# A hybrid layer on eight cores: weight slots released singly, S5 states in strips, a first FFN group in halves, and two attention scores issued together

## The chip, the cores and the metric

The kernel runs on all 8 cores of one Trainium2 chip. The metric is device time in microseconds of the slowest core. Each core computes 64 of the 512 output rows and shares nothing with the others: it reads a frame of the tokens before its own and recomputes what it needs from them.

## The reference

One layer, in fp32, of width 1024 on 512 tokens. A projection of the normed input feeds four mixers, whose outputs are concatenated, projected, and followed by a gated FFN:

```python
def hybrid_layer(x, ...):
    h = rmsnorm(x, norm1_g)
    proj = h @ w_in
    o_a = gated_deltanet(a_q, a_k, a_v, a_z, a_a, a_b, ...)      # 4 heads, chunks of 64 tokens
    o_b = moba_attention(m_q, m_k, m_v)                          # 4 heads of 64
    o_c = mla_attention(c_q, c_kv, c_kr, ...)                    # 4 heads of 96
    o_d = s5_ssm(s_u, ...)                                       # 16 groups of 16 channels, 64 states
    x = x + jnp.concatenate([o_a, o_b, o_c, o_d], axis=-1) @ w_out
    h = rmsnorm(x, norm2_g)
    gate, val = jnp.split(causal_dwconv(h @ ffn_w_up, ffn_conv_w), 2, axis=-1)
    return x + (jax.nn.silu(gate) * val) @ ffn_w_down
```

With 512 tokens and blocks of 256, MoBA attends to every earlier key, so it is plain causal attention here. S5 is a linear recurrence with complex diagonal transition; its state at the start of a core's window comes from products of all earlier inputs with powers of the transition.

## The kernel before

Activations lie transposed, features on the 128 partitions, tokens along the free dimension. WIN is 66, the core's 64 tokens and 2 before them. `mm` is one matmul; `strips` (L646) splits the weights into two halves of 64 columns, which go to the two partition halves of the output. An fp32 matmul shows as two records in the trace, each with a weight load.

**The order** of all work ahead of the FFN is written out by hand in PLAN (L69 to L82): a list of steps which each engine walks, doing its own part of every step in that order. A word such as `mlavA` stands for the product on TensorE and then the copy out of PSUM on ScalarE; `mk1:1-5` are parts 1 to 4 of a tile's product, and `mk1!` its evacuation. The stretch around the scores reads

```
... glu.0 rec.0.1 rec.1.0 glu.1 score.0 rec.0.2 mlak1! rec.1.1 mlavA score.1 score.2 mlavB:0-1
rec.1.2 diag.0 rec.0.3 rec.1.3 mlavB! diag.1 rec.0.4 pt.0 rec.1.4 rec.0.5 score.3 diag.2 pt.1 rec.0.6
```

**S5 states** (step z, L891 on TensorE, L1575 on VectorE): tokens before the window are multiplied with the powers of the transition. z.0 takes four of the eight state tiles, z.1 the other four; each matmul takes both groups of a tile (128 weight columns, 32 channels in 4 blocks), so half of each output belongs to the wrong group, and VectorE multiplies with coefficients `bbd` that are zero there, and reduces. GpSimd combines the results in horner (L1768), when su is there.

**Scores** (step score, L948 on TensorE, L1264 on ScalarE, L1626 on VectorE): scores u = 0 to 3 are MoBA's heads (contraction over 64 partitions, the lower or upper half), 4 to 7 MLA's. Each is a product of 512 columns and a second matmul that adds the mask in bf16, into bank 6 or 7 by turns. VectorE takes the row maximum, ScalarE the exp, with the sum. Bank 7 is also used by S5's gate (`glu`), which ScalarE reads with a sigmoid (`glu_sig`). Score u waits for the exp of score u - 2, which had the same bank.

**Recurrence of the gated delta net** (steps rec, gws, gfin, gout, gfac, gouT): two pairs of heads, 7 states each; `late_dve` at MIXED is their gated output, `kv_ps` counts the states' products.

**FFN** (from L1003): 11 up groups of four tiles of 128 features, 6 down units. In each up group three tiles are strips and one (WHOLE, L116) is a matmul of 128 weight columns over 96 columns. h2, the input, is made by VectorE in two halves (`h2_dve`, L1649). The sum of squares for the norm is taken by a product with ones in group 1.

**Weights** come as units of 2 MB on the SP queue, in order. FFN_SLOTS (L378) names the place of each: up 3, up 4 and down 1 go over the delta net's buffers (S_GDN to S_GDN + 2), after the waits that `slot_free` (L547) gives.

## Time and profile before

| | us |
|---|---|
| median of 3 runs | 301.24 |
| the three runs | 314.12, 301.24, 298.96 |
| the profiled execution, its own time | 297.41 |
| its span, slowest core (core 5) | 295.6 |
| span of its fastest core (core 2) | 287.2 |

The profile shows one execution. The span runs from the first to the last instruction of a core; the execution's time is 1.8 us longer. A row of a timeline gives the start, the length, the engine and line, the operation with what it writes and reads, and how many; where a row ends in brackets, they give the idle time before it and what ended it. PE is TensorE's matmuls, PEld its weight loads, DVE is VectorE, ACT ScalarE, POOL GpSimd, SP the engine that issues the transfers. "issue" is idle time for which the profile shows no cause.

### The profile page before, as it was taken

The numbers are of one execution on the slowest core, as the hardware profiler recorded it, in microseconds if no ns is written. First come the engines' busy times: TensorE is split into PE (matmuls) and PEld (weight loads), VectorE is DVE, ScalarE is ACT, GpSimd is POOL, SyncE is SP. The second block draws the span as 40 slices with busy tenths as digits, with TensorE's granted clock in tenths as the row PEclk, the third lists the DMA queues.
The fourth block names the chain that finished last, engine by engine and source line by source line (L and its number), as shares of the span: only waits on it lengthen the run. The fifth ranks groups of instructions, "written<-read, shape, count | busy, mean of one in ns | idle before, by whom it ended". The sixth has DMA issues, their size and how long they took to land.

```text
span 295.6 us, 7667 instructions; the slowest of 8 cores (287.2 to 295.6 us)
## 1 busy us (share of the span) xinstructions
PE 271.7 (92%) x3320; PEld 194.1 (66%) x3320; DVE 142.2 (48%) x370; ACT 102.6 (35%) x230; POOL 60.9 (21%) x126
## 2 busy tenths in 40 slices
PE   7699899999999999999999999875998999998992
PEld 2244434458778865689888567665887778785950
DVE  1988574976136567632484565412033233414151
ACT  2622458336550000142477944311131130311132
POOL 9510079992120200007521200000000000000000
PEclk9799999988999999999999999999979999999998
DMA  6999808173000002806339999799999999996001
GB/s 180 287 334 295 292 7 221 64 151 140 14 0 9 13 20 29 270 4 176 150 106 299 304 348 295 226 286 320 319 340 310 365 321 337 335 299 222 9 2 35
DMA packets 12209, 57.17 MB, mean 193 GB/s; under 512 B 6544, under 2 KB 6800, under 8 KB 8720
## 3 DMA queue, kind: packets, MB, share of 16 engines
q1 hardware_dynamic: 12176, 56.69, 61.5%
q8 instruction: 26, 0.43, 0.6%
q14 instruction: 7, 0.06, 0.1%
HBM read 56.16 MB, written 0.52 MB: 192 GB/s over the span
## 4 chain that ended last, share of the span: by engine, by line
PE 83%; DVE 6%; ACT 5%; issue 3%; DMA 1%; SPq 0%; DVEq 0%; ACTq 0%
PE ps L644 80%; PE ps L755 2%; DVE hT L1372 1%; DMA hT<-frame 1%; ACT arena L1092 1%; DVE magz L1662 1%; PE ps L718 1%; DVE gq L1334 1%; ACT L1060 0%; ACT L1145 0%; ACT L1095 0%; ACT magz L1304 0%; DVE arena L1566 0%; DVE s5w L1410 0%; DVE mok L1649 0%
## 5 line engine op out<-in xcount | busy, mean ns | idle before, releaser
L644 PE MATMUL ps<-hT,ring 128*64 128x66 f32 (+2 forms) x432 | 69.2, 337 | 5.4 <-DVE hT L1372 3.3
L644 PEld LDWEIGHTS ps<-hT,ring 128*64 128x64 f32 (+1 forms) x432 | 33.9, 154 | 36.0 <-issue 34.1
L644 PE MATMUL ps<-mok,arena 128*64 128x66 f32 (+1 forms) x672 | 30.3, 230 | 3.1 <-issue 3.1
L644 PEld LDWEIGHTS ps<-mok,arena 128*64 128x64 f32 (+1 forms) x672 | 29.1, 145 | 5.3 <-issue 4.6
L644 PE MATMUL ps<-ring,hT 128*128 128x256 f32 x128 | 31.0, 398 | 0.3 <-ACT arena L1126 0.3
L644 PEld LDWEIGHTS ps<-ring,hT 128*128 128x128 f32 x128 | 24.8, 198 | 5.3 <-issue 1.8
L1304 ACT ACTIVATE magz<-const,vec 128x64 f32<-128x64 f32 x44 | 11.7, 336 | 42.3 <-DVE const L1656 42.3
L1656 DVE TENSOR_TENSOR const<-ps,gate 128x264 f32<-128x264 f32 x11 | 4.8, 433 | 42.7 <-PE ps L644 33.6
L1662 DVE SCALAR_TENSOR_TENSOR magz<-const,vec,magz 128x64 f32<-128x64 f32 x88 | 18.2, 280 | 13.3 <-ACT magz L1304 13.3
L644 PEld LDWEIGHTS ps<-arena 128*64 128x64 f32 (+1 forms) x444 | 21.0, 146 | 5.4 <-issue 4.2
L644 PE MATMUL ps<-arena 128*64 128x64 f32 (+1 forms) x444 | 23.7, 234 | 0.4 <-ACT arena L1242 0.2
L1067 ACT ACTIVATE arena<-ps 64x512 f32<-64x512 f32 x12 | 7.1, 591 | 18.4 <-PE ps L755 18.2
L644 PE MATMUL ps<-mix,ring 128*64 128x66 f32 x256 | 8.9, 224 | 2.1 <-issue 1.4
L1372 DVE TENSOR_SCALAR hT<-hT,n 128x512 f32<-128x512 f32 x8 | 7.9, 997 | 5.9 <-ACT arena L1080 5.9
L644 PEld LDWEIGHTS ps<-mix,ring 128*64 128x64 f32 x256 | 8.0, 138 | 3.7 <-issue 2.8
L644 PEld LDWEIGHTS ps<-mok,ring 128*64 128x64 f32 (+1 forms) x224 | 9.8, 145 | 0.8 <-issue 0.6
L644 PE MATMUL ps<-mok,ring 128*64 128x66 f32 (+1 forms) x224 | 10.0, 230 | 0.0
L644 PE MATMUL ps<-ring,gkv 128*64 128x512 f32 x40 | 9.2, 599 | 0.2 <-DVE gkv L1667 0.2
L1630 DVE TENSOR_REDUCE smx<-ps 66x1 f32<-66x512 f32 x8 | 5.5, 687 | 8.0 <-PE ps L644 7.8
L1334 DVE SCALAR_TENSOR_TENSOR gkv<-ps,vec,gkv 128x511 f32<-128x511 f32 (+2 forms) x9 | 6.7, 746 | 4.6 <-ACT gkv L1110 4.4
L644 PE MATMUL ps<-ones 128*128 128x512 f32 x10 | 7.2, 875 | 1.7 <-POOL gq L1694 1.7
L644 PEld LDWEIGHTS ps<-utok,arena 128*128 128x128 f32 x64 | 7.9, 193 | 1.2 <-issue 1.0
(302 smaller groups left out, 423.4 us busy)
## 6 DMA issues: line engine op xcount, KB each, us to landing
ring<-weights SPq DMA_DIRECT2D x11, 2048.0 KB, 15.7
arena<-weights SPq DMA_DIRECT2D x8, 2048.0 KB, 19.8
hT<-weights SPq DMA_DIRECT2D x2, 2048.0 KB, 18.6
hT<-frame SPq DMA_DIRECT2D x8, 256.0 KB, 6.1
ring<-weights SPq DMA_DIRECT2D x4, 512.0 KB, 11.1
rot<-weights SPq DMA_DIRECT2D x2, 1024.0 KB, 12.5
s5w<-weights SPq DMA_DIRECT2D x2, 1024.0 KB, 15.1
const<-constants SPq DMA_DIRECT2D x1, 1482.0 KB, 14.7
```

What stands on the lines that cost most here:

```text
L644: return pe.matmul(out, lhsT, rhs, start=start, stop=stop)
L718: ins = pe.transpose(bank(b, P, P * m), power[:, r, s0 + m, :], ident)
L755: ins = pe.transpose(YT[:, c, :], s["X"][:, c], ident)
L1067: act.activation(half(blocks_of[p]["Y"], e)[:, :, e, :], YT[:, :, CH * e:CH * e + CH], ACT.Copy).then_inc(invT_ready[p], 1)
L1092: ins = act.activation(power[:, 1, s], C("steps"), ACT.Exp, scale=s5p[:, 3, s:s + 1])
L1304: act.activation(conv[g % 2][:, m], up_sb[g % 2][:, m, HALO:WIN], ACT.Copy, scale=V("taps", 2 * 2 * JF + tile_of(g, m))).then_inc(up_tap, 1)
L1334: ins = dve.scalar_tensor_tensor(dst[:, skip:], src, V("conv", 6 * tap + col), dst[:, skip:], ALU.mult, ALU.add)
L1372: dve.tensor_scalar(frame(k), frame(k), n1[:, k:k + 1], None, ALU.mult).then_inc(gained, 1)
L1630: link(dve.reduce_max(smx[:, 0, u:u + 1], bank(6 + u % 2)[0:WIN], axis=AX.X))
L1656: dve.tensor_tensor(up_sb[g % 2], up, rstd_row.unsqueeze(1).broadcast_to([P, 4, WIN]), ALU.mult).then_inc(up_scaled, 1)
L1662: dve.scalar_tensor_tensor(t, up_sb[g % 2][:, m, tap:tap + OWN], V("taps", 2 * JF * tap + m // 2 * JF + 2 * g + m % 2), t, ALU.mult, ALU.a ...
```

## The change

1. The slots over the delta net are released one by one: up 3's when pair 0's seventh state product is done, up 4's with pair 0's gated output (and pair 1's seventh state product), down 1's with pair 1's.
2. The S5 states are one step. Each matmul takes one group: 64 weight columns, 16 channels in 4 blocks, into one partition half. All eight state tiles fit in two banks, and the coefficients are `bbar`, without zeros.
3. The first up group is computed in two halves over the input: k = 0 to 3 for all four tiles, then k = 4 to 7, each half waiting for its half of h2. Its fourth tile is strips too, as is the sum of squares in group 1.
4. The scores of MoBA's heads 0 and 1 are issued in score.0, those of 2 and 3 in score.2: two products, then two mask products. score.1 and score.3 are empty on TensorE. score.0 now waits for the sigmoids, score.2 for both exps of the pair before. ScalarE and VectorE keep their order.

```diff
-uA! uB mk0:0-2 gv.1 mk0:2-3 z.0 mk0:3-8 mk0! mk1:0-1 z.1 mk1:1-5 m1.0.4 mk1:5-7 m2.0.4 m1.1.4 mk1:7-8 m1.0.5
+uA! uB mk0:0-2 gv.1 mk0:2-3 z.0 mk0:3-8 mk0! mk1:0-1 mk1:1-5 m1.0.4 mk1:5-7 m2.0.4 m1.1.4 mk1:7-8 m1.0.5
...
-        zprod = tmp[:, 0:4 * L].rearrange("p (m s b c) -> p m s b c", m=4, s=ST // 2, b=BLK)
+        zprod = tmp[:, 0:4 * L].rearrange("p (m s b c) -> p m s b c", m=4, s=ST, b=BLK)
...
-            first.update({S_GDN + n: [(late_dve[p], MIXED) for p in range(PAIRS)] for n in range(3)})
+            first.update({S_GDN: [(kv_ps[0], NCH - 1)], S_GDN + 1: [(late_dve[0], MIXED), (kv_ps[1], NCH - 1)],
+                          S_GDN + 2: [(late_dve[1], MIXED)]})
...
                 elif step == "z":
 
-                    if arg == 0:
-                        for p in range(PAIRS):
-                            pe.wait_ge(pre_dve[p], ATT_DONE)
-                        pe.wait_ge(*used("uB"))
-                        pe.wait_ge(*used("lt3"))
-                        pe.wait_ge(*used("lt2"))
-                    else:
-                        pe.wait_ge(z_used, 1)
+                    for p in range(PAIRS):
+                        pe.wait_ge(pre_dve[p], ATT_DONE)
+                    pe.wait_ge(*used("uB"))
+                    pe.wait_ge(*used("lt3"))
+                    pe.wait_ge(*used("lt2"))
                     for r in range(2):
-                        for m in range(ST // 2):
-                            s = ST // 2 * arg + m
-                            ins = mm(bank(6 + r, P, P * m).rearrange("p (b c) -> p b c", b=BLK), power[:, r, s, :],
-                                     utok[:, :, 32 * s:32 * s + 32])
+                        for s in range(ST):
+                            for g in range(2):
+                                at = NS * g
+                                out = bank(6 + r, BLK * GW, BLK * GW * s)[at:at + NS].rearrange("p (b c) -> p b c", b=BLK)
+                                ins = mm(out, power[:, r, s, at:at + NS],
+                                         utok[:, :, 2 * GW * s + GW * g:2 * GW * s + GW * g + GW])
                     ins.then_inc(z_ps, 1)
...
                     if arg == 0:
-                        pe.wait_ge(z_used, 2)
+                        pe.wait_ge(z_used, 1)
...
                         pe.wait_ge(*used("zm"))
-                    if u == 1:
                         pe.wait_ge(glu_sig, 2)
                     if u == H:
                         pe.wait_ge(*used("mlak1"))
                         pe.wait_ge(*used("mlaq"))
                         pe.wait_ge(krot, 1)
                         pe.wait_ge(kcopy, H - 1)
-                    if u >= 2:
+                    if m == 0 and u % 2:
+                        continue
+                    if m == 0 and u:
+                        pe.wait_ge(p_exp, u)
+                    elif u >= 2:
                         pe.wait_ge(p_exp, u - 1)
                     if m == 0:
-                        r = slice(HD * (h % 2), HD * (h % 2) + HD)
-                        q_, k_ = moq[r, h // 2], mok[r, h // 2]
+
+                        for e in range(2):
+                            r = slice(HD * e, HD * e + HD)
+                            mm(bank(6 + e)[0:WIN], moq[r, h // 2], mok[r, h // 2], True, False)
                     else:
-                        q_, k_ = q96[:, h], k96[:, h]
-                    mm(bank(6 + u % 2)[0:WIN], q_, k_, True, False)
-                    mm(bank(6 + u % 2)[0:WIN], ident16[:], mask16[:], False, True).then_inc(sc_ps, 1)
+                        mm(bank(6 + u % 2)[0:WIN], q96[:, h], k96[:, h], True, False)
+                    for b in ((6, 7) if m == 0 else (6 + u % 2,)):
+                        mm(bank(b)[0:WIN], ident16[:], mask16[:], False, True).then_inc(sc_ps, 1)
...
-            pe.wait_ge(h2_dve, 2)
             for what, n in FFN_SEQ:
...
                         pe.wait_ge(x2_sq, 2)
                         for k in range(KD):
-                            ins = mm(bank(6, WIN), ones[:], sqT[:, k], k == 0, k == KD - 1)
+                            ins = strips(bank(6, WIN), ones[:], sqT[:, k], k == 0, k == KD - 1)
                         ins.then_inc(row_ps, 1)
...
                     if g >= 2:
                         pe.wait_ge(up_scaled, g - 1)
-                    for m in range(4):
-                        for k in range(KD):
-                            w = weights_at(u, L * k + P * m, P)
-                            if m in WHOLE:
-
-                                ins = mm(bank(4 + g % 2, WIDE, WIN * m), w, h2_flat[:, WIN * k:WIN * k + WIDE],
-                                         k == 0, k == KD - 1)
-                            else:
-                                ins = strips(bank(4 + g % 2, WIN, WIN * m), w, h2T[:, k], k == 0, k == KD - 1)
+                    for n in range(4 * KD):
+
+                        m, k = divmod(n, KD) if g else (n // 4 % 4, n // 16 * 4 + n % 4)
+                        if g == 0 and n % 16 == 0:
+                            pe.wait_ge(h2_dve, n // 16 + 1)
+                        first, last_ = (k == 0, k == KD - 1) if g else (n == 0, n == 4 * KD - 1)
+                        w = weights_at(u, L * k + P * m, P)
+                        if m in WHOLE and g:
+
+                            ins = mm(bank(4 + g % 2, WIDE, WIN * m), w, h2_flat[:, WIN * k:WIN * k + WIDE], first, last_)
+                        else:
+                            ins = strips(bank(4 + g % 2, WIN, WIN * m), w, h2T[:, k], first, last_)
                     ins.then_inc(up_done, 1)
...
                 elif step == "z":
 
-                    dve.wait_ge(z_ps, arg + 1)
-                    if arg:
-                        dve.wait_ge(zred_ready, 1)
-                    mine = slice(ST // 2 * arg, ST // 2 * arg + ST // 2)
+                    dve.wait_ge(z_ps, 1)
                     for m, (zi, bi) in enumerate(((0, 0), (1, 1), (0, 1), (1, 0))):
-                        z = bank(6 + zi).rearrange("p (s b c) -> p s b c", s=ST // 2, b=BLK)
-                        coef = bbd[:, bi, mine].rearrange("p s g c -> p s (g c)").unsqueeze(2).broadcast_to(
-                            [P, ST // 2, BLK, 2 * GW])
+                        z = bank(6 + zi).rearrange("p (s b c) -> p s b c", s=ST, b=BLK)
+                        coef = bbar[:, bi].unsqueeze(2).broadcast_to([P, ST, BLK, GW])
                         ins = dve.tensor_tensor(zprod[:, m], z, coef, ALU.mult)
                     ins.then_inc(z_used, 1)
-                    dve.wait_ge(z_used, arg + 1)
+                    dve.wait_ge(z_used, 1)
                     for m in range(4):
-                        ins = dve.reduce_sum(zred[:, m, mine], zprod[:, m], axis=AX.X)
+                        ins = dve.reduce_sum(zred[:, m], zprod[:, m], axis=AX.X)
                     ins.then_inc(zred_ready, 1)
...
-                    dve.wait_ge(zred_ready, 2)
+                    dve.wait_ge(zred_ready, 1)
...
-                    pool.wait_ge(z_ps, 2)
+                    pool.wait_ge(z_ps, 1)
...
-                    pool.wait_ge(zred_ready, 2)
+                    pool.wait_ge(zred_ready, 1)
```

## Rows read from the trace of the kernel before

**Rows 1.** the page's chain of work that ended last, shares of the span by engine

```profile
PE 83%; DVE 6%; ACT 5%; issue 3%; DMA 1%; SPq 0%; DVEq 0%; ACTq 0%
```

**Rows 2.** timeline, stretch of the S5 states: start us, us, engine, line, operation, count

```profile
107.95 1.95 PE L644 MATMUL ps<-utok,arena 128*128 128x128 f32 x16
...
108.66 7.38 SPq L615 DMA_DIRECT2D arena<-subs_dram  x16
...
109.73 5.32 PE L644 MATMUL ps<-hT,ring 128*128 128x512 f32 x12
...
114.89 1.95 PE L644 MATMUL ps<-utok,arena 128*128 128x128 f32 x16
...
120.11 1.03 PE L755 MATMUL ps<-const,arena 128*64 128x128 f32 x8
```

**Rows 3.** timeline, VectorE in the second round of the S5 states

```profile
119.39 2.47 DVE L1589 TENSOR_REDUCE zred<-arena 128x16 f32<-128x512 f32 x4
```

**Rows 4.** timeline, strip products of m1 and m2, and what follows

```profile
129.16 2.08 PE L644 MATMUL ps<-arena 128*64 128x64 f32 x64
...
131.07 2.97 PE L644 MATMUL ps<-hT,ring 128*64 128x66 f32 x96
```

**Rows 5.** timeline, TensorE at the first scores

```profile
165.16 1.07 PE L644 MATMUL ps<-mok,moq 64*66 64x512 f32 x2
...
168.18 1.07 PE L644 MATMUL ps<-mok,moq 64*66 64x512 f32 x2
...
169.18 0.40 PE L644 MATMUL ps<-mask,ident 66*66 66x512 bf16 x1
...
169.51 1.07 PE L644 MATMUL ps<-mok,moq 64*66 64x512 f32 x2
...
170.75 1.03 PE L644 MATMUL ps<-ring,ckv 128*128 128x256 f32 x4
```

**Rows 6.** timeline, ScalarE and VectorE at the first scores

```profile
165.77 0.52 ACT L1262 ACTIVATE gate<-ps,vec 128x66 f32<-128x66 f32 x2
...
166.61 0.69 DVE L1630 TENSOR_REDUCE smx<-ps 66x1 f32<-66x512 f32 x1
...
168.28 1.18 ACT L1169 ACTIVATE att<-ps 64x512 f32<-64x512 f32 x2
...
169.49 0.60 ACT L1173 ACTIVATE att<-ps 128x512 f32<-128x512 f32 x1
...
170.52 0.68 ACT L1274 ACTIVATE const<-ps,smx 66x512 f32<-66x512 f32 x1 [0.43 <-DVE smx L1631]
```

**Rows 7.** windows of core 6: PE, PEld, DVE, ACT, POOL busy, clock, DMA share, GB/s

```profile
260.00:264.00 4.00, 1.55 (x53) 1.41 (x50) 1.95 (x9) 0.85 (x4) 0.00 (x0) 1.00 0.99 357
264.00:268.00 4.00, 4.00 (x38) 3.88 (x32) 0.00 (x0) 0.00 (x0) 0.00 (x0) 0.55 0.89 281
268.00:272.00 4.00, 4.00 (x14) 1.32 (x15) 2.38 (x10) 1.37 (x5) 0.00 (x0) 0.60 0.12 47
```

**Rows 8.** timeline, start of the FFN

```profile
203.75 0.43 DVE L1649 TENSOR_TENSOR mok<-x2T,vec 128x264 f32<-128x264 f32 x1
...
205.04 0.51 PE L644 MATMUL ps<-mok,hT 128*64 128x66 f32 x9 [1.41 <-DVE mok L1649]
...
211.45 1.93 PE L644 MATMUL ps<-mov,ones 128*128 128x66 f32 x16
...
219.30 1.13 PE L644 MATMUL ps<-mok,rot 128*128 128x96 f32 x8
...
221.26 1.09 PE L644 MATMUL ps<-const,x2T 128*64 128x128 f32 x16
```

**Rows 9.** windows of core 5, the same columns as rows 7

```profile
184.00:188.00 4.00, 2.85 (x81) 2.58 (x81) 2.10 (x8) 1.55 (x7) 0.00 (x0) 1.00 0.53 225
```

**Rows 10.** whom TensorE waited for: us in total, times, longest us

```profile
PE ps L644 <- issue: 7.0, 6, 1.6
```

**Rows 11.** the page's DMA queues: packets, MB, share of 16 engines

```profile
q8 instruction: 26, 0.43, 0.6%
```

## The prediction

> **What bounds the kernel now.** I first read the chain that ended last, by engine [rows 1]: 83% of the span is PE, so only what shortens, delays or idles the PE queue moves the end. I then read the timeline at each place that the diff touches, because PE executes in program order and the question at each is what it would wait for next: the S5 states [rows 2, 3], the price of strips [rows 4], the first four attention scores [rows 5, 6], the clock [rows 7], the start of the FFN [rows 8], the transfers [rows 9], and last the view of whom PE waited for and the queues [rows 10, 11]. The reader should see that PE meets few waits, and that each edit therefore counts in full only as long as it makes no new wait. All times are those of core 5, the slowest.
>
> **S5 states in strips.** Before, z.0 and z.1 are 16 records each (an fp32 matmul is two records). From the start of z.0 to the next product is 109.73 - 107.95 = 1.78 us, 0.111 a record; two of them are 3.56 us. After, 32 matmuls of 64 weight columns and 64 moving columns are 64 records. The nearest row is m1 and m2 back to back, with exactly this shape: 64 records in 131.07 - 129.16 = 1.91 us [rows 4], 0.030 each, which is possible only if the two column halves overlap. The change of shape between the mk products and the strips costs something, for which I put 0.15. So 3.56 - 1.91 - 0.15 = **1.5 us saved**. Bounds: with no overlap each record takes half of 0.111, and nothing is saved; without the change of shape it is 1.65. DVE drops one of two rounds of four products and four reductions; the reductions alone take 2.47 us [rows 3]. That is not on the path, but it is the cover the gain needs: the second round ends at 121.9, and the first M1 mask would be due at about 120.8 once PE is early. What is due next on PE is the transposes of m1.0.4, at 120.11 before and 118.6 after. They wait for the solved sub-blocks, 16 transfers issued from 108.66 on over 7.38 us; the eight of pair 0 are issued by 112.4, six us ahead. GpSimd's horner waits for su, later in PE's own order, so it moves along. The gain is kept.
>
> **The scores of two heads.** One score is product to product 169.51 - 168.18 = 1.33 us [rows 5]: 1.00 for the fp32 product, 0.33 for the bf16 mask and what follows. A pass over 512 columns is 0.43 (12 records from 109.73 to 114.89 [rows 2]), so 0.14 of the 1.00 is the change of shape. A pair has four passes in program order, A A B B, of which A and B read different partition halves. If none overlap they take 1.72; if all do, 0.86. No row has two such products side by side; the nearest are the column strips, whose halves overlap nearly fully but alternate over many pairs. I take overlap of the middle two only, three passes, 1.29. A pair then is 1.29 + 0.14 + 0.33 + 0.21 for the second mask = 1.97 us against 2 x 1.33 = 2.66, which alone would save 0.7 a pair.
> The Trainium skill (TensorEngine Tiling (Array Packing), Theoretical Speedup) gives up to 2x where the contracted dimension is at most 64. By that rule a pair would be 1.54, and the sum below 0.9 us lower. No run here shows it yet.
>
> But two waits move. First, score.0 now waits for both sigmoids, since its second product writes bank 7. PE is there at 165.16, the sigmoids end at 165.77 + 0.52 = 166.29 [rows 5, 6], so the first pair starts at 166.33. Before, score.0's own product covered this time. Second, score.2 stands directly behind mlavA in the plan and now waits for the exp of **both** heads of the first pair, and ScalarE has that exp behind other work. In ScalarE's order: the product of 165.16 led to the maximum of 166.61, 1.45 later; with one pass more it is 1.88, so the first maximum is at 168.2, and with 0.69 for it and some 0.3 for its scaling and hand-over the first exp starts at 169.2. Then come, in order, the exp (0.68), mlak1's evacuation (1.21 to the next), mlavA's (0.60) and the second exp (0.68): 172.4, with the hand-over 172.5. PE ends the first pair at 166.33 + 1.97 = 168.3, and rec.0.2, rec.1.1 and mlavA take 1.69 (168.18 less 166.49, the end of the old score.0). So PE stands idle from 170.0 to 172.5, **a new wait of 2.5 us**. The second pair ends at 172.5 + 1.97 = 174.5, where mlavB starts; before it started at 170.75. That is 3.75 late. Later score.3 is no longer there (1.33), so **2.4 us are lost** on PE. Everything behind it (mlavB, both recurrences, pt.0, the outputs) is in PE's order and moves with it. With full overlap of products it is 1.55 (0.43 off each pair), with none 3.3.
>
> **The clock.** Core 6 shows what such a stop brings [rows 7]: PE is busy 1.55 of 4 us, and in the next two stretches the granted clock is 0.55 and 0.60, that is the lower level, 1.2 GHz, most of the time; 4 x 0.45 + 4 x 0.40 = 3.4 us of work at full clock is lost. The new stop is as long. I count one fall of half that length, and since part of the recurrence there hangs on DVE and not on PE, 1.3 of the 1.7 us. Bounds 0 and 3.4.
>
> **The start of the FFN.** up 0 begins when the first half of h2 is ready, 203.75 + 0.43 = 204.18, not at 205.04 [rows 8]: with the hand-over 0.82 earlier. Its first half is 64 records, 1.9 us at the strip pace, and the second half of h2 arrives 0.8 later, so no wait opens within it. The wide tile of an up group is 16 records in 221.26 - 219.30 = 1.96; as 32 strip records at 0.030 it is 0.96, 1.0 less in up 0. The sum of squares, 16 records in 1.93 by its row, of which 0.1 is the tail of the last (z's row says 1.95 where the next product starts after 1.78), becomes 32 strip records too, 0.9 less. Together **2.7 us saved**. If strips do not overlap here (0.055 a record) only 1.1 is left. All weights of up 0 to up 2 are there, and up 2's wait for the norm row is some 8 us away, so nothing takes the gain.
>
> **GDN slots.** The load of up 3 leaves the queue after rec.0.6 instead of after both gated outputs; up 4 and down 1 keep their place. It fills the dip in which the transfers were busy 0.53 of 4 us [rows 9], 1.9 us of transfer time (4 x 0.47). But the view of PE's waits names no transfer in the FFN [rows 10]: weights come early enough. The SP queue has only later loads behind this wait. Worth 0; above, at most 1.9 if a transfer were what hides behind "issue".
>
> **Sum.** -1.5 - 2.7 + 2.4 + 1.3 = -0.5 on the profiled 297.41: 296.9. The median of the runs shown, 301.24, is 1.3% above the profiled execution, and one of the three, 314.12, is far from the two others. I scale by the mean of these two, 300.1: 300.1 x 296.9 / 297.41 = **299.6 us**.
>
> **Rivals.**
> 1. *The wait is cheap.* The products overlap fully and no clock fall follows: -1.5 - 2.7 + 1.55 = -2.65, own time 294.8, scaled 297.4. For it: one core's rows are all that ties a fall to a stop. Against: they tie it closely.
> 2. *The wait is dear, slower than before.* As in forecast, but the clock stays low as long as on core 6: -1.5 - 2.7 + 2.4 + 3.4 = +1.6, scaled 301.7. It decides for slower as soon as the clock costs over 1.8. Against: this stretch is only partly PE's.
> 3. *More instructions, more idle time under "issue".* PE idles 7.0 us in six places that nothing releases, up to 1.6 each [rows 10], mostly in the FFN. PE has 64 more matmul records (z 32, up 0 16, squares 16), each with a weight load, and code arrives in 26 packets of 0.43 MB in all, 16 KB each [rows 11]. If these places are late code, shorter strips run through it faster: two more such stops are +3.2, with the forecast +2.7, scaled 302.8. The reverse fits too: code blocks now end elsewhere, or the earlier transfer of up 3 relieves the FFN, and if 5.4 of the 7.0 go (1.6 left) the time is 294.2, over 2% faster with rival 1's terms. The Trainium skill (Runtime: NRT & Kernel Launch, Instruction fetch mechanics) says that a block of 256 instructions is fetched ahead and mostly hidden; by that rule this rival is worth 0.
>
> **How the numbers follow.** Forecast 0.46, rival 1 0.22, rival 2 0.18, rival 3 0.14 (two thirds of it slower). From rival 1's side with fewer "issue" stops to rivals 2 and 3 with a pair that does not overlap, the range is 294.5 to 304.0; the forecast's own range is 298 to 301. About 2%, 6 us, is what a measurement of this kernel can tell from no change. Faster by more needs rival 1 and vanished stops: 0.11. Slower by more needs rivals 2 and 3 together: 0.08. Within: 0.81.
>
> **What would show it.** In the profile after: z as one group of 64 records in some 1.9 us; PE idle before the second pair, released by ScalarE's exp, near 2.5 us; products of two heads starting 0.4 (not 0.0 or 0.9) apart; a granted clock under 1 within some us after it; up 0 starting 0.4 after the first sum of x2. A second pair without a wait, or no strip gain in up 0, would make the prediction wrong, and so would a total of "issue" idle time far from 7 us.

## The result, and the profile after

| | before | after |
|---|---|---|
| median, us | 300.1 | 305.7 |
| ratio to before, 95% interval | | 1.019 (1.011 to 1.027) |
| profiled execution, its own time | 297.41 | 304.75 |
| its slowest core's span | 295.6 | 303.0 (core 7) |
| mean of the eight cores' spans | 292.6 | 299.0 |
| idle time of PE under "issue", mean of the eight cores | 4.9 | 7.8 |

The change makes the kernel 1.9% slower, 5.6 us between the medians. The interval leaves open whether it is more or less than 2%, but not that it is slower. The predicted 299.6 us and its range up to 304.0 both missed. The ratios, and the ranges of executions below, leave disturbed executions out.

Page of the kernel after, slowest core: the span, the forty slices of the granted clock, the queue of instructions, the chain by engine, which answers to [rows 1, 11].

```profile
span 303.0 us, 7784 instructions; the slowest of 8 cores (296.5 to 303.0 us)
...
PEclk9598899999999999999999999999879889889999
...
q8 instruction: 27, 0.44, 0.6%
...
PE 77%; ACT 8%; DVE 7%; issue 4%; DMA 1%; SPq 0%; DVEq 0%; ACTq 0%
```

PE's share of the chain fell from 83% to 77%, though PE is still the engine in whose order everything stands. What PE waited for (us in total, times, longest), answering to [rows 10]:

```profile
PE ps L645 <- issue: 8.6, 6, 3.9
...
PE ps L645 <- ACT const L1281: 2.3, 1, 2.3
```

**The S5 states**, timeline of PE and VectorE on core 7, answering to [rows 2, 3]:

```profile
110.89 2.08 PE L645 MATMUL ps<-utok,arena 128*64 128x64 f32 x64
112.91 8.85 PE L645 MATMUL ps<-hT,ring 128*128 128x512 f32 x20
121.60 1.03 PE L756 MATMUL ps<-const,arena 128*64 128x128 f32 x8
...
115.54 2.46 DVE L1592 TENSOR_REDUCE zred<-arena 128x32 f32<-128x512 f32 x4
```

One group of 64 records takes 112.91 - 110.89 = 2.02 us. From its start to m1.0.4 it is 10.71 us, before 120.11 - 107.95 = 12.16: **1.45 saved**, and the same on every core.

**The scores**, same core, answering to [rows 5, 6]:

```profile
167.25 0.52 ACT L1269 ACTIVATE gate<-ps,vec 128x66 f32<-128x66 f32 x2
...
167.92 1.08 PE L645 MATMUL ps<-mok,moq 64*66 64x512 f32 x4 [1.20 <-ACT gate L1269]
168.93 0.62 PE L645 MATMUL ps<-mask,ident 66*66 66x512 bf16 x2
...
170.36 0.68 ACT L1281 ACTIVATE prob<-ps,smx 66x512 f32<-66x512 f32 x1 [1.28 <-DVE smx L1634]
...
172.74 0.67 ACT L1281 ACTIVATE const<-ps,smx 66x512 f32<-66x512 f32 x1
...
173.56 1.08 PE L645 MATMUL ps<-mok,moq 64*66 64x512 f32 x4 [2.33 <-ACT const L1281]
...
175.02 1.03 PE L645 MATMUL ps<-ring,ckv 128*128 128x256 f32 x4
```

Both waits are where they were foretold: 1.20 us for the sigmoids, 2.33 for the second exp. The two heads' products take 168.93 - 167.92 = 1.01 us, what one head took before: they overlap fully. A pair with its masks is 175.02 - 173.56 = 1.46 us.

**The start of the FFN**, same core, answering to [rows 8]:

```profile
209.82 0.43 DVE L1649 TENSOR_TENSOR x2T<-x2T,ps 128x264 f32<-128x264 f32 x1 [9.24 <-PE ps L645]
...
210.86 3.29 PE L645 MATMUL ps<-mok,hT 128*64 128x66 f32 x105 [0.68 <-DVE mok L1652]
...
218.05 1.48 PE L645 MATMUL ps<-mok,hT 128*64 128x66 f32 x22 [3.90 <-issue]
```

up 0 does start early, waiting 0.68 us for the first half of h2 where it was 1.41. But after 105 of its 128 records PE stands still for 3.90 us, under "issue".

**Where the time went.** The span cut at rows that all kernels have; each figure is the mean over the eight cores of the difference between two starts in the timeline. The marks are: the start of z; m1.0.4; ScalarE's table load after it (near 150); score.4, the first product of `att` and `q`; VectorE's first sum of x2; its first and its last sum with the norm row in the FFN (`const<-ps,gate`); the end. "Light" is explained with the experiments.

| us | before | after | after, again | before, light | after, light |
|---|---|---|---|---|---|
| z to m1.0.4 | 12.2 | 10.7 | 10.7 | 12.2 | 10.7 |
| m1.0.4 to table load | 30.9 | 30.9 | 30.9 | 30.9 | 30.9 |
| scores: to score.4 | 25.9 | 27.9 | 28.7 | 25.9 | 28.7 |
| output products: to x2 | 25.4 | 29.3 | 30.3 | 25.0 | 24.7 |
| FFN start: to the first up group | 10.7 | 11.2 | 11.5 | 9.2 | 6.9 |
| FFN: to the last up group | 68.4 | 69.1 | 66.4 | 63.3 | 63.0 |
| span | 292.6 | 299.0 | 298.3 | 286.0 | 284.7 |

The states gain 1.5, the scores lose 2.0, the output products lose 3.9, in a stretch in which no product was changed, and the start of the FFN, which should have gained 2.7, loses 0.5. z itself starts 0.7 later in this execution, which no part of the change touches. Each column is one execution: the two of the changed kernel differ by up to 2.7 us in a stage and by 0.7 in the span.

### The profile page after: what moved, and what is told of

Same layout as the page of the kernel before. It is cut to its first block, busy times and chain, and to the rows that moved or that the text cites. A ratio compares the mean times of both kernels' runs of the same rounds, so it can differ in the third digit from the quotient of the medians.

```text
span 303.0 us, 7784 instructions; the slowest of 8 cores (296.5 to 303.0 us)
## 1 busy us (share of the span) xinstructions
PE 273.0 (90%) x3384; PEld 194.4 (64%) x3384; DVE 137.2 (45%) x362; ACT 102.6 (34%) x230; POOL 61.4 (20%) x126
## 4 chain that ended last, share of the span: by engine, by line
PE 77%; ACT 8%; DVE 7%; issue 4%; DMA 1%; SPq 0%; DVEq 0%; ACTq 0%
PE ps L645 75%; PE ps L756 2%; DVE hT L1379 1%; DMA hT<-frame 1%; ACT arena L1099 1%; ACT att L1176 1%; DVE arena L1488 1%; DVE magz L1665 1%; PE ps L719 1%; ACT arena L1249 1%; DVE gq L1341 1%; DVE smx L1633 0%; ACT L1265 0%; ACT L1261 0%; ACT L1067 0%
## 5 line engine op out<-in xcount | busy, mean ns | idle before, releaser
L645 PE MATMUL ps<-hT,ring 128*64 128x66 f32 (+2 forms) x432 | 72.7, 349 | 5.6 <-DVE hT L1379 4.0
L645 PEld LDWEIGHTS ps<-hT,ring 128*64 128x64 f32 (+1 forms) x432 | 35.4, 159 | 38.2 <-issue 36.5
L645 PEld LDWEIGHTS ps<-mok,arena 128*64 128x64 f32 (+1 forms) x672 | 30.4, 151 | 2.5 <-issue 1.8
L645 PE MATMUL ps<-mok,arena 128*64 128x66 f32 (+1 forms) x672 | 31.4, 237 | 0.3 <-issue 0.3
L645 PE MATMUL ps<-ring,hT 128*128 128x256 f32 x128 | 29.3, 382 | 0.3 <-ACT arena L1133 0.3
L645 PEld LDWEIGHTS ps<-ring,hT 128*128 128x128 f32 x128 | 23.8, 190 | 4.8 <-issue 1.8
L1311 ACT ACTIVATE magz<-const,vec 128x64 f32<-128x64 f32 x44 | 11.7, 336 | 41.6 <-DVE const L1659 41.6
L645 PE MATMUL ps<-mok,ring 128*64 128x66 f32 (+1 forms) x224 | 10.9, 242 | 0.0
L645 PE MATMUL ps<-ring,gkv 128*64 128x512 f32 x40 | 10.0, 642 | 0.2 <-DVE gkv L1670 0.2
L645 PE MATMUL ps<-mok,hT 128*64 128x66 f32 x128 | 4.9, 239 | 4.6 <-issue 3.9
L1529 DVE TENSOR_TENSOR arena<-ps,const 128x512 f32<-128x512 f32 x4 | 2.8, 692 | 13.7 <-PE ps L645 13.7
```

Of the source, the lines that this page charges most:

```text
L645: return pe.matmul(out, lhsT, rhs, start=start, stop=stop)
L1311: act.activation(conv[g % 2][:, m], up_sb[g % 2][:, m, HALO:WIN], ACT.Copy, scale=V("taps", 2 * 2 * JF + tile_of(g, m))).then_inc(up_tap, 1)
```

## The experiments

Kernels that were run together on one chip share their runs of the kernel before, whose medians were 299.4 to 299.8 us, and 299.1 in the last group. The theories: **late code** (TensorE's instructions arrive late while the transfers are busy; strips use them up faster), against **pace** (a step costs what its records cost) and against mere noise of "issue".

### Each part alone, and each part left out

`only_release` has the first of these hunks, `only_up` the second with the strips of up 0 and of the squares, `only_scores` the third, `only_states` the fourth; the `without_` kernels have the whole change but the named one.

```diff
-            first.update({S_GDN + n: [(late_dve[p], MIXED) for p in range(PAIRS)] for n in range(3)})
+            first.update({S_GDN: [(kv_ps[0], NCH - 1)], S_GDN + 1: [(late_dve[0], MIXED), (kv_ps[1], NCH - 1)],
...
+                        if g == 0 and n % 16 == 0:
+                            pe.wait_ge(h2_dve, n // 16 + 1)
...
+                    if m == 0 and u:
+                        pe.wait_ge(p_exp, u)
...
+                                ins = mm(out, power[:, r, s, at:at + NS],
```

> Only the delta net's slots are released singly. Theory 1 (the scores' wait is the loss, transfers are hidden): within 0.5 us of the kernel before, the issue idle time as before. Theory 2 (up 3's earlier load keeps the transfer engines full through the output stage, and TensorE's code arrives late there): 2 to 4 us slower, with idle time under issue between the first MLA score and the sum of x2 that the kernel before doesn't have. Theory 3 (lower clock in the FFN comes from denser strips): clock in the FFN as before.

> Only MoBA's scores are issued in pairs. Theory 1: from ScalarE's table load ahead of the scores to the first MLA score 27.5 us instead of 25.85, so 1.6 us slower, or 3 where the clock falls in the wait. Theory 2: 1.6 slower too, and nothing else changes. Theory 3: no granted clock of 0.81 in the FFN.

> Only the first up group in halves, with its fourth tile and the sum of squares as strips. By the prediction's step 2.7 us faster. Theory 2 (code late in the FFN's start, so shorter matmuls in more records only wait longer): from the first sum of x2 to the first scaled up tile 10 to 11 us as before, no gain. Theory 3 (clock): a granted clock of 0.81 appears in the FFN on most cores, 2 to 4 us slower in all.

> Only the S5 states in strips. The stage gives 1.44 us on every core as in the full change. Theories 1 and 3: the end is 1.4 us earlier. Theory 2: TensorE's code has 64 more instructions ahead of the FFN, so its blocks end elsewhere; the gain may be taken back by idle time under issue in the output stage, without any other edit.

> The whole change but the slots' release. In only_release the stretch from the first MLA score to the sum of x2 was 28.2 to 31.8 us instead of 24.7 to 26.9, with TensorE's code unchanged. If the transfer of up 3 is what delays code there, this stretch falls back from about 29.3 in the changed kernel to 27 (the states' code shift alone gave 26.8 to 30.0). If code position alone does it, it stays at 29. End: 0.3 to 1% faster than the changed kernel by the first, the same by the second.

> The whole change but the paired scores. Theory: the stretch from ScalarE's table load to the first MLA score is 25.85 again on every core, with no fall of the clock at 170 to 175; ratio to before 1.004 (states 0.995, up 1.006, release 1.003). If the granted clock of 0.81 in the FFN comes from release, states and up together, it is still there and the ratio is nearer 1.01.

> The whole change but the first up group and the squares. If the strips at the FFN's start wait for code, the stretch from the sum of x2 to the first scaled up tile is 9.2 to 10 us instead of 10.2 to 12.4; ratio to before about 1.008. If the early start had gained anything, this is slower than the changed kernel.

> The changed kernel unaltered, on the chip of the three others. If the granted clock of 0.81 in the FFN belongs to the change, it is there again on most cores, and the ratio is near 1.019. If it came with the chip or the hour, it is absent or also in the others of this call, and the ratio is the product of the four single edits, 1.0102 x 1.0057 x 1.0029 x 0.9952 = 1.014.

| kernel | ratio to before | 95% | "issue", mean us |
|---|---|---|---|
| only_states | 0.9952 | 0.9908 to 0.9996 | 4.6 |
| only_release | 1.0029 | 0.9991 to 1.0067 | 7.1 |
| only_up | 1.0057 | 1.0021 to 1.0093 | 9.3 |
| only_scores | 1.0102 | 1.0062 to 1.0141 | 4.7 |
| without_up | 1.0037 | 0.9995 to 1.0080 | 5.2 |
| without_scores | 1.0150 | 1.0046 to 1.0254 | 8.3 |
| without_release | 1.0217 | 1.0165 to 1.0269 | 11.8 |
| after_again | median 306.1 us | | 10.0 |

Only the states gain; with full transfers that kernel is the one version here that beats the kernel before, and only just. The halves with their strips, which were to give 2.7 us, cost 0.6% alone. The last four kernels ran on one chip and can be set side by side: the whole change took 304.1 and 306.1 us, without_release 304.3 to 306.0, without_scores 299.4 to 302.3, without_up 298.5 to 301.1. So leaving out the up strips brings most of the loss back, leaving out the paired scores nearly as much, and the release alone nothing. The parts do not add up: the product of the four single ratios, 1.014, lies in the interval of 1.019, but the products of three would be 1.004 for without_scores and 1.011 for without_release, both under their intervals. "issue" is highest where the up strips are in: 9.3 with them alone, 5.2 in the whole without them; but the release alone has 7.1.

Two expectations missed here. only_release was to be 2 to 4 us slower if up 3's load delays code, and is 0.3%, within its noise. And without_up was to start the FFN in 9.2 to 10 us: it takes 11.5, no less than the whole change (11.2 and 11.5); what it gets back stands behind that, in the FFN up to the last up group, 63.5 us against 69.1 and 66.4. The granted clock of 0.81 that the first profile of the change shows in its FFN is in none of the seven partial kernels and not in after_again, so nothing ties it to the change.

`only_release` shows "issue" with nothing changed on PE. Timeline of core 5, PE, in the output products; first the kernel before:

```profile
195.79 1.50 PE L644 MATMUL ps<-mix,ring 128*64 128x66 f32 x44 [0.32 <-ACT mix L1286]
198.73 0.80 PE L644 MATMUL ps<-mix,ring 128*64 128x66 f32 x20 [1.43 <-issue]
```

and then only_release:

```profile
197.31 1.50 PE L645 MATMUL ps<-mix,ring 128*64 128x66 f32 x44 [0.32 <-ACT mix L1287]
202.95 0.80 PE L645 MATMUL ps<-mix,ring 128*64 128x66 f32 x20 [4.13 <-issue]
```

PE stops after the same 44th record, for 1.43 us in the one and 4.13 in the other. Between them only the load of up 3 has moved, into a stretch where the transfers were at 0.53. The output products take 30.1 us (mean) against 25.4. The start of the FFN is 1.2 shorter and the FFN 1.1 shorter, so part comes back, and the ratio can't be told from 1. And without_release is not faster than the whole change, though its output products take 27.9 us and not 29.3: the FFN behind them takes 71.5 instead of 69.1. Moving the load did not remove stops, it moved them.

`only_scores` has the wait of 2.33 us and what follows it. Windows of core 0 (PE, PEld, DVE, ACT, POOL busy, clock, DMA share, GB/s):

```profile
168.00:172.00 4.00, 1.67 (x6) 0.75 (x7) 1.07 (x4) 3.11 (x7) 0.00 (x0) 0.85 1.02 352
172.00:176.00 4.00, 4.00 (x13) 1.69 (x10) 0.84 (x2) 0.83 (x3) 0.00 (x0) 0.50 1.03 332
176.00:180.00 4.00, 3.96 (x96) 3.67 (x96) 2.79 (x12) 0.93 (x2) 0.00 (x0) 0.79 0.76 209
```

PE was busy 1.67 of 4 us, and then the clock is 0.50, the lower level, 1.2 GHz. The second pair's products take twice as long:

```profile
171.23 1.98 PE L644 MATMUL ps<-mok,moq 64*66 64x512 f32 x4 [2.33 <-ACT const L1279]
173.14 1.06 PE L644 MATMUL ps<-mask,ident 66*66 66x512 bf16 x2
```

From the table load to score.4 the stage is 25.9 us before. Where the clock stays up it is 27.5 (+1.6, what full overlap gives in the prediction's own sum), and 29.1 in the mean of this kernel's cores (+3.2): six of the eight fell.

### Taking the transfers away

```diff
+                    m = m // 4 if u >= U_UP0 else m
                     if m > 0:
                         sp.dma_start(piece[:, 0:m]
...
-            link(act.activation(stat[:, 3:4], bank(1, 1), ACT.Ln, scale=1.0 / D, bias=fixed[:, 0:1]))
+            link(act.activation(stat[:, 3:4], bank(1, 1), ACT.Ln, scale=1e-12 / D, bias=fixed[:, 0:1]))
```

`before_light` is the kernel before with this, `after_light` the kernel after with it. Both leave out three quarters of the columns of each FFN weight unit and so compute a wrong result; TensorE's instructions are the same.

> The kernel before, but every FFN weight unit brings only the first quarter of its columns; the rest of each slot keeps what was there, so the FFN works on wrong weights, and the final norm's scale is made 1e-12 times smaller so that its logarithm stays in range. TensorE's instructions are the same. If the idle time under issue is code that comes late because the transfer engines are full, it falls from 1.6 to 8.1 us a core (mean 4.9) to under 1, and the time falls by 4 to 8 us. If it is something in TensorE, it stays.

> The changed kernel with the same cut of the FFN's transfers (a quarter of each unit, wrong weights, the final norm's scale 1e-12 times smaller). If full transfer engines are what takes the gain of the first up group, the stretch from the sum of x2 to the first scaled up tile is now 2.7 us shorter than in before_light, as the prediction's step said, and idle time under issue is under 1 us instead of about 10. Against before_light the kernel is then -1.4 (states) -2.7 (up) +1.6 to 3 (scores) = 0 to 2.5 us faster. If strips themselves don't pay there, the stretch is the same in both.

before_light came to 289.6 us, 0.968 (0.964 to 0.973) of before; after_light to 290.5, 0.971 (0.967 to 0.974). For before_light that is 10 us less, where 4 to 8 were expected. Its "issue" is 4.6 us less in the mean over cores and its spans 6.6; what the rest of the gain is was not looked into. "issue" all but disappears: 0.3 to 0.8 us on four cores of before_light, nothing on the others; one stop of 1.7 on one core of after_light. The start of the FFN on core 0, VectorE's first sum of x2 and of the first up group; before_light:

```profile
201.02 0.43 DVE L1647 TENSOR_TENSOR x2T<-x2T,ps 128x264 f32<-128x264 f32 x1 [6.13 <-PE ps L645]
...
210.21 0.43 DVE L1657 TENSOR_TENSOR const<-ps,gate 128x264 f32<-128x264 f32 x1 [7.48 <-ACT gate L1294]
```

after_light, with PE's rows of up 0 and of the squares:

```profile
203.00 0.43 DVE L1650 TENSOR_TENSOR x2T<-x2T,ps 128x264 f32<-128x264 f32 x1 [5.92 <-PE ps L646]
...
209.63 0.43 DVE L1660 TENSOR_TENSOR const<-ps,gate 128x264 f32<-128x264 f32 x1 [4.92 <-ACT gate L1301]
```

```profile
204.05 3.97 PE L646 MATMUL ps<-mok,hT 128*64 128x66 f32 x128 [0.69 <-DVE mok L1653]
207.82 1.14 PE L646 MATMUL ps<-mov,ones 128*64 128x66 f32 x32
208.76 0.67 PE L646 MATMUL ps<-mok,rot 128*64 128x66 f32 x16
```

9.19 us against 6.63: **2.56 saved, the 2.7 of the prediction** (2.3 in the mean over cores, one of which has the stop). up 0's 128 records follow one another without a stop, 3.77 us in all, and the squares are 0.94. So the price was right, and what ate it is something that light transfers take away. The output products, too, are 25.0 and 24.7: the 3.9 us are gone. And still after_light is not faster than before_light as a whole: the mean of its cores' spans is 1.2 us shorter, but the slowest core decides, and with the wait at the scores (2.33 us here, too) its mean granted clock is 0.959, where the other seven have 0.976 to 0.992.

### Is it the number of records?

```diff
-WHOLE = (3,)
+WHOLE = ()
```

`all_strips` makes every tile of every up group strips, in the kernel before; `all_strips_light` does it with light transfers.

> The kernel before with the fourth tile of all 11 up groups as strips, too, nothing else. The pace theory (a step costs what its records cost on TensorE) takes the price of the prediction: 1.0 us less for each group, -11 us, or less where a load of weights then ends later than TensorE's need of it, which would show as a wait on a transfer and not as 'issue'. The late-code theory: the group's matmuls become 128 records in place of 112, each with its weight load, run in less time, so TensorE asks for code a sixth more often; idle time under 'issue' grows by most of what the strips save, several us more than in the kernel before, and the time is within 1% of before or over it.

> The same with light transfers: of each weight unit of the FFN only the first quarter of the columns is loaded, so the weights used are wrong, and the final norm's scale is smaller, as in the other light kernels. Both theories expect here the gain of the pace: beside the kernel before with light transfers (289.6 us, 0.968) some 11 us less, 278 to 280 us, ratio about 0.93, and no idle time under 'issue'. If the strips do not save 1.0 us a group here, the price of the strip was wrong and not its cover.

all_strips: 304.4 us, **1.018** (1.012 to 1.025). all_strips_light: 277.8 us, **0.931** (0.927 to 0.934), which is 11.7 us under before_light. The same edit is worth -11.7 us with light transfers and +5.5 with full ones; the pace's price, 11 times 1.0, was right once the transfers are out of the way. PE's waits in all_strips, slowest core, and the place of the first long one:

```profile
PE ps L644 <- issue: 14.3, 8, 3.8
PE ps L644 <- DMA ring<-weights: 2.6, 1, 2.6
```

```profile
217.15 0.46 PE L644 MATMUL ps<-mok,s5w 128*64 128x66 f32 x9
220.74 0.59 PE L644 MATMUL ps<-mok,s5w 128*64 128x66 f32 x6 [3.13 <-issue]
```

The same place in all_strips_light, same core:

```profile
212.91 0.99 PE L645 MATMUL ps<-mok,s5w 128*64 128x66 f32 x15
213.73 0.27 PE L645 MATMUL ps<-const,x2T 128*64 128x128 f32 x1
```

"issue" is 13.7 us in the mean over cores against 4.9 before: 8.8 of the 11 us are handed back there. Part of the rest is the clock, 0.94 in the mean over cores where it was 0.98 before: each core spends 7 to 14 us of the FFN at the lower level, 1.2 GHz, against 0 to 7 before, and six of them 51 to 73 us at 0.81. That the 0.81 is not what eats the gain is seen on cores 0 and 1, which do not have it: from the first to the last up group they take 69.1 and 71.1 us, 2.9 and 2.7 more than before, and not 11 less. How the rest divides was not tried. all_strips_light has 1.0 us of "issue" (0 to 2.4 a core), where none was expected, and no 0.81.

### Where the code packets stand

The DMA view of ever narrower windows places each packet of the queue of instructions. On the changed kernel, core 7, one lies in 215.74 to 215.84 and covers over half of that window:

```profile
q8 instruction: 1, 0.02, 57.5%
```

PE goes on at 218.05, 2.2 us after the packet began. All stops of that core over 0.4 us end 2.2 to 3.3 us after such a packet began: 187.15 after 183.9, 202.35 after 200.0, 209.26 after 206.8. In the kernel before they are 2.4 to 4.0 us behind one (core 5: 198.73 after 196.2, 206.86 after 204.4, 215.03 after 212.4, 223.85 after 219.9), in all_strips 2.3 to 3.7 (core 2: 220.74 after 217.6, 236.10 after 233.2, 244.53 after 240.8). Over all eighteen traces it is 2.2 to 4.5 us for stops over 0.4 us, with a median of 2.5.

**Where the stops stand in the code.** A count of TensorE's records in the traces (matmuls, weight loads and its sequencer's steps together, in order of start) settles what stops there. The eighteen traces have 649 stops of TensorE under "issue" (over 0.15 us). The number of the instruction at each of them leaves 187 or 188 on division by 256, on every core and in every kernel, whatever product is under way there; so any two stops are a whole multiple of 256 instructions apart, to within one. It is so in pad32 too, whose 128 added instructions come ahead of all else. The 6866 records of the changed kernel are 26.8 times 256, and its queue of instructions has 27 packets of 16 KB. So a stop stands where one block of code ends and the next begins.

The same count gives the moment at which TensorE passes from one block to the next, and with it how long after that the next code packet begins. In the first 45 us of the FFN the median is 4.5 us in before and 1.7 in before_light, 3.9 in after and 0.9 in after_light, 4.6 in all_strips and 1.2 in all_strips_light. The code is the same in each pair; full transfers put its packets off. An estimate from these: a block is there some 4.6 + 2.5 = 7.1 us after TensorE entered the one before it with full transfers, and 1.2 + 2.5 = 3.7 with light ones. At the strip pace of 0.030 us, the 128 records of a block are 3.8 us: no stop in the second case, one of some 3.3 us in the first. The stop in the changed kernel's up 0 is 3.90, those of all_strips are up to 4.30. all_strips on core 2 shows it in a row: its packets come 6.6 to 8.3 us apart (203.5, 210.2, 217.6, 225.9, 233.2, 240.8, 249.1), those of all_strips_light 3.7 and 4.2 (211.1, 214.8, 218.9). Full transfers do not delay every packet alike: on core 3 of the changed kernel two stand 3.5 us apart (211.0, 214.5).

### Weaker and failed probes

`half_wide` starts up 0 in halves but keeps the wide tile and the whole squares:

```diff
-                        if m in WHOLE and g:
+                        if m in WHOLE:
+                            wide = WIN if g == 0 and k == 3 else WIDE
```

> Before, with the first up group in halves over the input, but its fourth tile as whole 128-column matmuls (in one place 66 instead of 96 columns wide) and the squares' sum too, so TensorE has no more instructions than before. If the added records are what costs in only_up (ratio 1.0057), this is 0.99 to 1.00, and idle time under issue near 5 us instead of 9. If the early start itself brings the FFN's idle time, it is as slow as only_up.

300.6 us, 1.004 (0.998 to 1.010), "issue" 3.8: without the added strips there are no more stops than before, but the early start isn't seen in the time either, which was to be 0.99 to 1.00.

`scores_replanned` is only_scores with mlavA's first part put ahead of score.0, and score.2 later:

```diff
-mlak0! mlak1:0-1 glu.0 rec.0.1 rec.1.0 glu.1 score.0 rec.0.2 mlak1! rec.1.1 mlavA score.1 score.2 mlavB:0-1
-rec.1.2 diag.0 rec.0.3 rec.1.3 mlavB! diag.1 rec.0.4 pt.0 rec.1.4 rec.0.5 score.3 diag.2 pt.1 rec.0.6
+mlak0! mlak1:0-1 glu.0 rec.0.1 rec.1.0 glu.1 rec.0.2 mlavA:0-1 mlak1! score.0 score.1 mlavA! rec.1.1 mlavB:0-1
+rec.1.2 diag.0 rec.0.3 rec.1.3 mlavB! diag.1 rec.0.4 score.2 pt.0 rec.1.4 rec.0.5 score.3 diag.2 pt.1 rec.0.6
```

> only_scores with another order of steps: rec.0.2 and mlavA's product ahead of score.0, mlak1's evacuation ahead of the first exp, mlavA's behind the second exp, and the second pair behind rec.0.4. TensorE then reaches the first pair when the sigmoids are done and the second when both exps are. Theory: the 1.20 and 2.33 us of waiting are gone, and with them the clock's fall at 170 to 175; from ScalarE's table load to the first MLA score 24.5 to 25.3 us instead of 25.85 before and 27.5 to 30.0 in only_scores; ratio about 0.997. If the pairs themselves cost, it stays above 1.00.

Timeline of core 0:

```profile
170.82 0.34 PE L644 MATMUL ps<-arena 128*64 128x64 f32 x4 [0.30 <-DVE gkv L1555]
...
172.58 1.08 PE L644 MATMUL ps<-mok,moq 64*66 64x512 f32 x4
173.59 0.62 PE L644 MATMUL ps<-mask,ident 66*66 66x512 bf16 x2
```

The wait is gone, and the fall of the clock in this stage with it. Yet the stage is 25.7 us against 25.9, not 0.5 to 1.3 less: the pair's saving isn't found again. Only one of its four executions can be compared, at 299.9 us against 299.8 before, so the time says nothing. Short waits of the recurrence for VectorE (0.27 and 0.30) stand there now; whether they are all of it was not tried.

`states_scores_replanned` joins that plan with the states in strips.

> The two parts that are sound, together: S5 states in strips, and the scores of two heads issued together, but with mlavA's first part ahead of score.0 and score.2 moved to where score.3's neighbours stand, so that its wait for the exps has ended. Expected: -1.45 from the states, 0 to -0.5 from the scores, 297.5 to 299 us, ratio 0.993 to 0.998; like the states alone (0.995).

298.2 us, 1.000 (0.997 to 1.004). It undercuts the changed kernel by 2%, but not the kernel before. The states' 1.45 us are there (10.7), and the output products take 27.9 where they were 25.4. In only_states they take 27.6. PE comes to the same loads 1.5 us sooner, and seems to give it back there.

`pad32` moves where the code blocks end:

```diff
+                    for n in range(32):
+                        mm(bank(7, 1), ones[:, 0:P], ones[:, 0:1])
```

> The kernel before with 32 tiny matmuls (one moving column each, 64 records and 64 weight loads, 128 instructions) ahead of the warm-up products at the start, where TensorE has nothing to do. It moves where each later block of code begins by half a block and changes no work. If the idle time under 'issue' hangs on where the blocks of code end, the stops stand at other places than before (before: the FFN's first groups) and their sum may go up or down by 2 us or so; if it hangs only on how fast records run while the transfers are busy, the sum stays near the 4.9 us (mean over cores) of before. The time in both is within 1% of before.

Its time tells little, for its start was not free: the padding and the warm-up lasted from 1.70 to 20.84, and the first product of 96 records began at 28.75 where it was 19.73 (core 5), so its best time, 308.6 us, is not within the 1% expected and has 9 us of its own making. "issue" is 6.6 us in the mean, within the 2 us expected of either theory. Where its stops stand tells more, as said above: each is at the end of a block of 256 instructions, and so half a block away from the work at which it stood before.

## Why the prediction was wrong

The step that failed is the one that let strips run at their price wherever they stand: "nothing takes the gain" at the start of the FFN. With it went the price of 0 for the slots. Neither looked at when TensorE's own code arrives.

**S5 states.** Predicted -1.5, measured -1.45 on every core; 64 records in 2.02 us (1.91 + 0.15 were put). The stage was right. "The gain is kept" held for the time of only_states (0.9952), but only just, and not in states_scores_replanned (1.000).

**The scores.** The waits were right to 0.2 us (1.17 and 2.5 predicted, 1.20 and 2.33 found), and so was the order behind them. The products overlap in all four passes, not in the middle two: 1.01 us for two heads. So the term of 2.4 was mis-sized and is 1.6, the bound named. The Trainium skill (TensorEngine Tiling (Array Packing), Theoretical Speedup) gives up to 2x here, and the runs agree: 1.01 us for a pair where one head took 1.00.

**The clock.** Predicted +1.3, measured +1.6 in the mean (only_scores 3.2 in the stage, less the 1.6). It differs from core to core: the clock fell there on six cores of eight in only_scores, on two and on six in the two profiles of the change. The two terms together were 3.7, and 3.2 alone, 2.0 and 2.8 in the two profiles of the change, are what was found.

**The start of the FFN: the step that failed.** "Together 2.7 us saved", and "nothing takes the gain". The cover that was looked at was weights, norm row and h2. The one that mattered was TensorE's own code: 2.56 us are saved with light transfers, but with full ones the stretch is 0.5 us longer (11.2 against 10.7), and 1.5 longer in only_up (12.2). The prediction had priced the strips by m1 and m2 at 129 us and carried that price to 205 us. Windows of the kernel before, core 5, the same columns as rows 7, tell the two places apart by the share of the transfers, 0.01 and 0.98:

```profile
128.00:132.00 4.00, 4.00 (x105) 3.61 (x105) 1.42 (x3) 1.78 (x3) 0.00 (x0) 1.00 0.01 4
...
204.00:208.00 4.00, 1.65 (x48) 1.56 (x50) 0.95 (x3) 0.59 (x2) 0.00 (x0) 1.00 0.98 313
```

**The slots.** "Worth 0; above, at most 1.9". As a ratio that holds (1.0029). But the earlier load of up 3 does act, and the sum had no term for the output products, which take 3.9 us longer in the whole change. On core 5 a code packet stands in the dip in the kernel before, 2.5 us after TensorE entered a block, and the next follows 5.4 us after an entry; in only_release, where up 3's load fills the dip, they are 4.7 and 7.3, and the stop behind the second grows from 1.43 to 4.13 us. In without_release the output products take 27.9 us against 29.3 and 30.3, but in without_scores they take 27.7 as well, and in only_states 2.2 more than before; how the 3.9 divide among the parts is not shown.

**The rivals.** Rival 3, more instructions and more idle time under "issue", is what happened, with its reason. It had a chance of 0.14 and a size of +3.2; the idle time grew by 2.9 us in the first profile and 5.1 in the second, and on top of that the saving of 2.7 beside which it stood wasn't there. The mistake in its sum was to leave the strips' gain standing beside the stops that consume it. The Trainium skill (Runtime: NRT & Kernel Launch, Instruction fetch mechanics) has blocks of 256 instructions fetched ahead, mostly hidden. The trace agrees on the 256; that the fetch is hidden holds here with light transfers (0 to 2.4 us of idle time a core), and fails with full ones (5.9 to 12.4 in the changed kernel).

**The sum, from its own terms.** -0.5 predicted; +3.2 for the start of the FFN (0.5 in place of -2.7); +3.9 for the output products; -1.7 for scores and clock (2.0 in place of 3.7); +0.7 in the rest of the FFN; +0.7 with which z started late: +6.3, where the mean of the spans grew by 299.0 - 292.6 = 6.4.

In the second profile of the changed kernel the terms behind the -0.5 are +3.5, +4.9, -0.9, -2.0 and +0.6, in all +5.6 where 5.7 was measured: the rest of the FFN, which has no 0.81 there, is shorter, the stages before it longer.

What stays open: that the stop is late code is shown by its place at the end of each block, by the packet before its end and by the light kernels. Whether a packet waits in its queue behind weight packets, or is asked for later when they are there, no view shows: only the two together are measured, 4.6 us against 1.2. Nor is it shown why the cost of one part depends on the others.

## What to carry to other kernels

Before pricing shorter or more numerous matmuls, look at the share of the transfers in that very stretch and at the idle time under "issue": where the one is full and the other isn't zero, a gain in pace is a demand for code and may come back negative (here -11.7 us with light transfers, +5.5 with full ones). To tell late code from another wait, count the instructions between two stops: here it is always a multiple of 256. Save records there, not only their length; that a dip in the transfers is best kept for a stretch of many short instructions is suggested by only_release, and was not tried. And a step that joins two others saves its products but collects both their waits: work out when the later of the two is released, then what the clock does after it.

## What was not expected of the hardware

- Two fp32 products of 512 columns on the two partition halves cost 1.01 us together, 1.00 one alone.
- A stop under "issue" ends 2.2 to 4.5 us after a code packet of 16 KB begins, and always stands at a whole number of blocks of 256 instructions. The packet begins 4.6 us (median) after TensorE entered the block before with full transfers, 1.2 with light ones (all_strips and all_strips_light).
- The 64 one-column records of pad32 took 13.7 us, 0.21 each, at a granted clock of 1.00, where a pass over 512 columns takes 0.43: short matmuls are no free padding.
- The granted clock has a value between its two levels for a while in some executions: 0.81 for 22 to 30 us of the FFN on all cores of the changed kernel's first profile, and not at all in its second. The times were alike (304.75 and 304.09 us), though the FFN up to the last up group took 69.1 us in the one and 66.4 in the other. Core 7 of the first, the same columns:

```profile
236.00:240.00 4.00, 4.00 (x85) 2.99 (x83) 0.70 (x4) 0.31 (x1) 0.00 (x0) 0.81 0.97 295
```
